# The retention's values as seven products of quarters in place of eight

## The edit

With rows A and weights B cut into quarters (A1x: row tiles 4 to 7, A2x: tiles 0 to 3; the second index of A and the first of B halve k; the second of B halves the columns), the retention's values are computed in Winograd's form of Strassen's algorithm: S1 = A21 + A22, S2 = S1 - A11, S3 = A11 - A21, S4 = A12 - S2; T1 = B12 - B11, T2 = B22 - T1, T3 = B22 - B12, T4 = B21 - T2 in the code's signs. The products are A12.B21, A11.B11, A22.T4, S1.T1, S4.B22, S2.T2 and S3.T3, each of 4 row tiles with 4 steps of k and three matmuls per step, with 512 columns. The sums are made on VectorE in place or in areas that are free by then, and are split anew: the high half on ScalarE (`part_high`), the low half on VectorE (`part_low`), each in two pieces of 128x1024. Sums of rows are made in tiles of 128x512 while `xT_raw` still holds the scaled rows, or from both halves where it doesn't. Two groups of PSUM banks are used, `sums` and `spread` (`chain`); some products go on summing on what is there (`begin=False`). ScalarE copies partial results to `values` (`keep`), and VectorE adds others to them (`join`). B11 and B21 are loaded twice, split directly and as copies for the sums; B12 and B22 once.

```diff
+    WEIGHTS = (2, 3, 0, 1)
+    LATE, EARLY_ROWS = slice(S // 2, S), slice(0, S // 2)
+    PARTS = ("T4", "T1", "S1", "S4", "B22", "S2", "T2", "S3", "T3")
+    PRODUCTS = ("A12.B21", "A11.B11", "A22.T4", "S1.T1", "S4.B22", "S2.T2", "S3.T3")
+    FOLLOWED = (2, 3, 0, 1)
...
+            def load_rows(name, first_k):
+                for h, t in enumerate(rows_of[name]):
+                    sp.wait_ge(summed, row_of(t))
+                    ks = slice(first_k + 2 * h, first_k + 2 * h + 2)
+                    sp.dma_start(in_rows(t), w_rows[:, ks, RV:RV + W]).then_inc(copies_in[name], 16)
+            def load_area(name, area, first_k):
+                sp.wait_ge(full, AHEAD_T)
+                for h in range(2):
+                    ks = slice(first_k + 2 * h, first_k + 2 * h + 2)
+                    sp.dma_start(pair_of(area, h), w_rows[:, ks, RV + W:RV + 2 * W]).then_inc(copies_in[name], 16)
...
+            for n in WEIGHTS:
+                load_w(n)
+            load_area("B12", b12, 0)
+            load_rows("B11", 0)
+            load_area("B22", b22_raw, HK)
+            load_rows("B21", HK)
+            sp.wait_ge(full, done_at("S1.T1"))
             for u, src in enumerate(first_weights(dram, "hgrn")):
                 sp.dma_start(ring_raw[:, u], src).then_inc(kept["asked"]["hgrn"][u], 16)
...
+            def part_high(name, summed_at=None, room=0):
+                if room:
+                    act.wait_ge(full, room)
+                for h in range(2):
+                    if summed_at:
+                        act.wait_ge(sum_ok, sum_at(summed_at.format(h)))
+                    nc.scalar.copy(pair_of(his[name], h), raws[name][h]).then_inc(part_hi_ok, 1)
+            def keep(name, product, j):
+                act.wait_ge(full, done_at(product, j))
+                nc.scalar.copy(out_of(name, j), sums[:, j, :]).then_inc(stored[0], 1)
...
+            keep("C11", "A12.B21", 0)
             high(2)
+            for j in range(1, 4):
+                keep("C11", "A12.B21", j)
+            part_high("T4", "T4 half {}", TT)
+            part_high("T1", "T1 half {}")
+            part_high("S1", "S1 tile 3 step 2")
+            act.wait_ge(part_lo_ok, part_at("T1", 1))
+            for j in range(4):
+                keep("C21", "A22.T4", j)
+            part_high("S4", "S4 half {} step 1", done_at("A11.B11"))
+            act.wait_ge(copies_in["B22"], 32)
+            part_high("B22", None, done_at("A22.T4"))
+            for j in range(4):
+                keep("C22", "S1.T1", j)
+            part_high("S2", "S2 half {} step 1", done_at("S1.T1"))
+            part_high("T2", "T2 half {}")
+            for j in range(4):
+                keep("C12", "S4.B22", j)
+            part_high("S3", "S3 half {} step 2", done_at("S4.B22"))
+            part_high("T3", "T3 half {}")
+            act.wait_ge(part_lo_ok, part_at("T3", 1))
...
+            def part_low(name, room=0):
+                if room:
+                    dve.wait_ge(full, room)
+                for h in range(2):
+                    dve.wait_ge(part_hi_ok, part_at(name, h))
+                    V.tensor_tensor(pair_of(los[name], h), raws[name][h], pair_of(his[name], h).bitcast(F32),
+                                    ALU.subtract).then_inc(part_lo_ok, 1)
+            def first_sum(t):
+                dve.wait_ge(scaled, scaled_at(t, 1))
+                V.tensor_tensor(s1_raw[:, :, t * P:(t + 1) * P], of_tile(raw, t, LEFT), of_tile(raw, t, RIGHT),
+                                ALU.add).then_inc(sum_ok, 1)
+            def first_sum_of_split(t):
+                out = s1_raw[:, :, t * P:(t + 1) * P]
+                V.tensor_tensor(out, of_tile(hT_hi, t, LEFT).bitcast(F32), of_tile(hT_hi, t, RIGHT).bitcast(F32),
+                                ALU.add).then_inc(sum_ok, 1)
+                for n, ks in enumerate((LEFT, RIGHT)):
+                    dve.wait_ge(sum_ok, sum_at(f"S1 tile {t} step {n}"))
+                    V.tensor_tensor(out, out, of_tile(hT_lo, t, ks).bitcast(F32), ALU.add).then_inc(sum_ok, 1)
+            def weight_sums():
+                dve.wait_ge(copies_in["B12"], 32)
+                dve.wait_ge(copies_in["B11"], 32)
+                for h in range(2):
+                    V.tensor_tensor(raws["T1"][h], pair_of(b12, h), raws["T1"][h],
+                                    ALU.subtract).then_inc(sum_ok, 1)
+                dve.wait_ge(copies_in["B22"], 32)
+                dve.wait_ge(full, TT)
+                for h in range(2):
+                    dve.wait_ge(sum_ok, sum_at(f"T1 half {h}"))
+                    V.tensor_tensor(raws["T2"][h], raws["B22"][h], raws["T1"][h], ALU.subtract).then_inc(sum_ok, 1)
+                dve.wait_ge(copies_in["B21"], 32)
+                for h in range(2):
+                    dve.wait_ge(sum_ok, sum_at(f"T2 half {h}"))
+                    V.tensor_tensor(raws["T4"][h], raws["T4"][h], raws["T2"][h], ALU.subtract).then_inc(sum_ok, 1)
+            def second_sums():
+                dve.wait_ge(full, done_at("A11.B11"))
+                for h in range(2):
+                    V.tensor_tensor(raws["S2"][h], raws["S1"][h], half_of_plain(hT_hi, "A11", h),
+                                    ALU.subtract).then_inc(sum_ok, 1)
+                for h in range(2):
+                    dve.wait_ge(sum_ok, sum_at(f"S2 half {h} step 0"))
+                    V.tensor_tensor(raws["S2"][h], raws["S2"][h], half_of_plain(hT_lo, "A11", h),
+                                    ALU.subtract).then_inc(sum_ok, 1)
+            def fourth_sums():
+                dve.wait_ge(part_lo_ok, part_at("S1", 1))
+                for h in range(2):
+                    dve.wait_ge(sum_ok, sum_at(f"S2 half {h} step 1"))
+                    V.tensor_tensor(raws["S4"][h], half_of_plain(hT_hi, "A12", h), raws["S2"][h],
+                                    ALU.subtract).then_inc(sum_ok, 1)
+                for h in range(2):
+                    dve.wait_ge(sum_ok, sum_at(f"S4 half {h} step 0"))
+                    V.tensor_tensor(raws["S4"][h], raws["S4"][h], half_of_plain(hT_lo, "A12", h),
+                                    ALU.add).then_inc(sum_ok, 1)
+            def last_weight_sum():
+                for h in range(2):
+                    V.tensor_tensor(raws["T3"][h], raws["B22"][h], raws["T3"][h], ALU.subtract).then_inc(sum_ok, 1)
+            def third_sums():
+                dve.wait_ge(full, done_at("S1.T1"))
+                for h in range(2):
+                    V.tensor_tensor(raws["S3"][h], half_of_plain(hT_hi, "A11", h), half_of_plain(hT_hi, "A21", h),
+                                    ALU.subtract).then_inc(sum_ok, 1)
+                for n, (name, op) in enumerate((("A11", ALU.add), ("A21", ALU.subtract))):
+                    for h in range(2):
+                        dve.wait_ge(sum_ok, sum_at(f"S3 half {h} step {n}"))
+                        V.tensor_tensor(raws["S3"][h], raws["S3"][h], half_of_plain(hT_lo, name, h),
+                                        op).then_inc(sum_ok, 1)
+            def join(name, src, j):
+                V.tensor_tensor(out_of(name, j), src, out_of(name, j), ALU.add).then_inc(stored[1], 1)
...
             scale(0)
+            diagonal(2)
+            first_sum(0)
             low(0)
             scale(1)
-            diagonal(2)
+            first_sum(1)
             low(1)
-            store(1, ORDER[1][1])
             scale(2)
+            first_sum(2)
             low(2)
+            weight_sums()
+            part_low("T4", TT)
+            first_sum_of_split(3)
+            part_low("T1", done_at("A12.B21"))
+            part_low("S1")
+            second_sums()
+            fourth_sums()
+            last_weight_sum()
+            part_low("S4", done_at("A22.T4"))
+            part_low("B22")
+            for j in range(4):
+                dve.wait_ge(full, done_at("A11.B11", j))
+                dve.wait_ge(stored[0], 4 + j + 1)
+                join("C11", chain(j), j)
+            part_low("S2")
+            part_low("T2")
+            third_sums()
+            part_low("S3")
+            part_low("T3")
+            for place, j in enumerate(FOLLOWED):
+                dve.wait_ge(full, done_at("S2.T2", place))
+                dve.wait_ge(stored[0], 16 + j + 1)
+                join("C12", chain(j), j)
             for u in range(2):
                 dve.wait_ge(kept["hgrn_split"][0], u + 1)
                 V.tensor_tensor(ring_lo[:, u], ring_raw[:, u], ring_hi[:, u].bitcast(F32),
                                 ALU.subtract).then_inc(kept["hgrn_split"][1], 1)
-            weights(2, 0)
-            for j in range(3, TT, 2):
-                weights(2, j // 2)
-                store(1, ORDER[1][j])
-            for j in range(1, TT, 2):
-                store(2, ORDER[2][j])
+            for place, j in enumerate(FOLLOWED):
+                dve.wait_ge(full, done_at("S3.T3", place))
+                join("C21", chain(j), j)
```

(215 more changed lines are left out.)

20 lines of the change are left out of this document (8 added, 12 removed).

## What the kernel has to compute

```python
def rmsnorm(x, g):
    xf = x.astype(jnp.float32)
    y = xf * lax.rsqrt(jnp.mean(xf * xf, axis=-1, keepdims=True) + EPS)
    return (y * g.astype(jnp.float32)).astype(x.dtype)
...
def reference(x, p, mix_norm, w_in, ...):
        h = rmsnorm(x, mix_norm[layer])
        proj = h @ w_in[layer]
        hq, hf, hi, hg, rq, rk, rv, rg, ga, gb = jnp.split(proj, split_at, axis=-1)
        lb = hgrn2_lower_bound(hg_lb_logits, layer)
        ya = hgrn2_mix(hq, hf, hi, hg, lb, hg_norm[layer])
        yb = retention_mix(rq, rk, rv, rg, pos, ret_norm[layer])
        merged = (jax.nn.sigmoid(ga) * (ya @ w_branch_a[layer])
                  + jax.nn.sigmoid(gb) * (yb @ w_branch_b[layer]))
        x = x + merged @ w_out[layer]
        h2 = rmsnorm(x, ffn_norm[layer]).reshape(B * S, D)
        x = x + hier_moe(h2, ...).reshape(B, S, D)
        hp = rmsnorm(x, ple_norm[layer])
        x = x + jax.nn.sigmoid(hp @ w_ple_gate[layer]) * (p[layer] @ w_ple_proj[layer])
    return rmsnorm(x, final_norm)
```

## Baseline

| | before |
|---|---|
| time, median of 3 | 1400.84 us (1399.39 to 1401.0) |
| profiled execution, time | 1400.82 us |
| profiled execution, span | 1399.0 us |
| TensorE matmul busy | 1377.6 us (98%) |
| VectorE busy | 915.6 us (65%) |
| ScalarE busy | 660.9 us (47%) |
| mean granted TensorE clock | 0.996 |

### Its profile

How to read it: one execution, slowest core, us unless ns; L and a number is a source line. 1 busy time by engine, 2 the same in 40 slices (tenths; PEclk the granted TensorE clock), 3 DMA queues, 4 the chain that set the end, 5 groups by cost and what they waited for, 6 DMA issues and landing times. The chain is left out here.

```text
span 1399.0 us, 18836 instructions
## 1 busy us (share of the span) xinstructions
PE 1377.6 (98%) x7501; PEld 1139.7 (81%) x7501; DVE 915.6 (65%) x1277; ACT 660.9 (47%) x873; POOL 77.9 (6%) x71
## 2 busy tenths in 40 slices
PE   9999999999999999999999999999999999999997
PEld 7788878887888888888878888887788888887786
DVE  6720366658776677655573334357899999999675
ACT  7421222213333433433351111256688888889666
POOL 0000000000000000000000000001222222222000
PEclk9999999999999999999999999999999999999999
DMA  9300111016443622133344336315999999995432
GB/s 333 120 1 0 53 31 32 16 32 177 127 123 100 271 60 61 63 113 97 120 139 135 105 105 239 100 76 197 386 418 418 420 414 407 402 381 223 166 136 91
DMA packets 121145, 241.05 MB, mean 172 GB/s; under 512 B 14432, under 2 KB 78560, under 8 KB 106336
## 3 DMA queue, kind: packets, MB, share of 16 engines
q1 hardware_dynamic: 110512, 218.56, 43.3%
q0 software_dynamic: 9248, 16.80, 3.2%
q10 hardware_dynamic: 1296, 4.46, 0.8%
HBM read 208.32 MB, written 44.04 MB: 180 GB/s over the span
## 5 line engine op out<-in xcount | busy, mean ns | idle before, releaser
L1876 DVE TENSOR_TENSOR two_chunk_lo<-two_chunk_raw,two_hi 128x2048 fp32r<-128x2048 f32 x96 | 216.9, 2286 | 18.8 <-ACT two_hi L1872 18.7
L1872 ACT CAST two_hi<-two_chunk_raw 128x2048 fp32r<-128x2048 f32 x96 | 180.9, 1918 | 0.5 <-ACT two_rows L2759 0.5
L3200 PE MATMUL two_banks<-two_hi,two_xT_hi 128*128 128x512 f32 x256 | 102.6, 401 | 1.0 <-DVE two_xT_lo L2326 1.0
L3202 PE MATMUL two_banks<-two_hi,two_xT_lo 128*128 128x512 f32 x256 | 100.1, 391 | 0.0
L3201 PE MATMUL two_banks<-two_chunk_lo,two_xT_hi 128*128 128x512 f32 x256 | 99.9, 390 | 0.0
L1560 ACT CAST mix_w_hi<-mix_w_raw 128x512 fp32r<-128x512 f32 x72 | 44.7, 621 | 104.3 <-DVE mix_w_raw L1668 54.4
L1673 DVE TENSOR_TENSOR mix_w_lo<-mix_w_raw,mix_w_hi 128x512 fp32r<-128x512 f32 x72 | 49.6, 689 | 45.1 <-ACT mix_w_hi L1560 44.7
L3042 PE MATMUL two_banks<-mix_y_hi,mix_w_hi 128*128 128x512 f32 x192 | 75.5, 393 | 2.2 <-PEq L148 2.2
L3043 PE MATMUL two_banks<-mix_y_lo,mix_w_hi 128*128 128x512 f32 x192 | 75.3, 392 | 0.0
L1786 PE MATMUL front_sums<-two_T_hi,mix_w_hi 128*128 128x512 f32 x192 | 75.3, 392 | 0.0
L3044 PE MATMUL two_banks<-mix_y_hi,mix_w_lo 128*128 128x512 f32 x192 | 75.3, 392 | 0.0
(11 more groups left out here) (398 smaller groups left out, 3331.7 us busy)
## 6 DMA issues: line engine op xcount, KB each, us to landing
two_chunk_raw<-w_e SPq DMA_DIRECT2D x102, 1024.0 KB, 13.1
mix_w_raw<-w_in SPq DMA_DIRECT2D x44, 512.0 KB, 3.8
quarter_sums<-two_T_buf_lo SPq DMA_DIRECT2D x32, 256.0 KB, 2.5
sigs<-two_staged SPq DMA_DIRECT2D x8, 1024.0 KB, 4.5
two_sig<-sigs SPq DMA_DIRECT2D x16, 512.0 KB, 4.4
two_r<-results SPq DMA_DIRECT2D x16, 512.0 KB, 5.1
heads_values<-x SPq DMA_DIRECT2D x8, 512.0 KB, 9.8
vals_w_raw<-w_in SPq DMA_DIRECT2D x8, 512.0 KB, 7.0
```

What stands on the lines that cost most here:

```text
L1872: self.nc.scalar.copy(self.high(n)[:], self.raw(n)[:]).then_inc(self.hi_ok, 1)
L1876: self.nc.vector.tensor_tensor(self.low(n)[:], self.raw(n)[:], self.high(n)[:].bitcast(F32), ALU.subtract).then_inc(self.lo_ok, 1)
L3200: nc.tensor.matmul(sums, xT_hi[u][:, k, :], hi[:, cols], start=(k == 0), stop=False)
L3202: mm = nc.tensor.matmul(sums, xT_lo[u][:, k, :], hi[:, cols], start=False, stop=(k == last))
```

## Expected

TensorE was taken as the bound: 48 matmuls fewer give back 10.9 us, waits for VectorE and handoffs take 4.3, net 6.6 us, so 1394.4 us, range 1391.5 to 1398.2 us.

## Timing with the edit

New time over old: 0.9916, so faster.

| | before | after |
|---|---|---|
| time, median | 1400.92 us (1399.39 to 1402.57, 4 executions) | 1389.86 us (1388.32 to 1391.49, 4 executions) |
| ratio | | 0.9916, 95% interval 0.9904 to 0.9929 |
| profiled execution, span | 1399.0 us | 1387.5 us |
| block of the retention's values: VectorE's copy at its start to the first hgrn projection | 55.30 to 142.68: 87.38 us | 55.54 to 132.92: 77.38 us |

The change makes the kernel 11.1 us faster, 0.8%. In the profile 10.0 us of the 11.5 us by which the span shrank come from the block itself, out of the 10.9 us that 48 matmuls are worth.

A forecast was written before the change was run, and what follows sets the result against it.

The forecast's parts named there:

- the count of matmuls: In the retention's values, seven products need 336 matmuls instead of 384; 48 fewer at 0.227 us each give back 10.9 us.
- the 4.3 us of waits: In the retention's values, TensorE waits for VectorE's operands at three places, plus handoffs; this leaves 6.6 of 10.9 us.
- A11.B11, for the last tile's scaling: A11.B11 writes banks the row factors are spread in; VectorE ends near 67.1 us, TensorE arrives at 66.1: 1.0 us lost.
- A22.T4, for T4: T4 needs further sums and low pieces on VectorE: ready at 78.7 us against TensorE's 78.0, 0.7 us lost.
- S4.B22, for S4 and B22: Before S4.B22, VectorE needs 2.2 us for S1's last tile, then 18 pieces: 102.1 us against 100.5, 1.6 us lost.
- handoffs between engines: Handoffs between the engines in the chains before these three products were put at 1 us together.
- the low half of a tile: On VectorE, making the low half of a tile was priced at 1.47 us.
- the gain would reach the end nearly whole: With TensorE busy 98% of the span, the net 6.6 us should reach the kernel's end nearly whole.
- The way to the other side: VectorE pieces take 1.6 us, not 1.18; roughly 28 before S4.B22 add 12 us, ending at 1406 us; slower given 0.06.

## Review

### Why the forecast had the direction right and the size too small

**What the change gains is the count of matmuls, and nearly all of it.** Seven products are 48 matmuls fewer, at 0.227 us from start to start: 10.9 us. The block of the retention's values shrank by 10.0 us, from 87.38 to 77.38. With 48 matmuls added to the changed kernel, whose results nobody reads, the time was 1401.64 us, 1.0008 of before, so the whole gain is that count; with 48 matmuls taken from the old kernel and no sums at all it was 1390.86 us, 0.3 us beside the changed kernel (1391.15 us). This step of the forecast, priced by the distance between starts and not by the 0.39 us that a row shows, was right.

**The step that failed is the 4.3 us of waits that were taken off it.** The forecast took TensorE to stand idle for that long while VectorE makes the new operands, and came to 10.9 - 4.3 = 6.6 us. Against the old kernel with 48 matmuls left out (a block of 76.5 us) the changed block is 0.9 us longer. Term by term:

| wait of TensorE for VectorE | forecast | measured |
|---|---|---|
| A11.B11, for the last tile's scaling | 1.0 us | 0: scaling ended at 66.36 us, TensorE came at 66.77 |
| A22.T4, for T4 | 0.7 us | 0.1 us |
| S4.B22, for S4 and B22 | 1.6 us | 0.7 us |
| handoffs between engines | 1.0 us | none seen apart from these |

The places were the right ones; the sizes were not. The first three terms are the difference of two chains up to S4.B22, counted from VectorE's copy at the start of the block. VectorE's was forecast at 46.8 us (55.3 to 102.1) and took 44.5 (55.54 to 100.05, the end of the last low piece of B22). TensorE's, its waits left out, was forecast at 43.5 us and took 43.9. So 46.8 - 43.5 = 3.3 us of waiting became 44.5 - 43.9 = 0.6, and 0.2 more in the first distances after the two waits. Of the 4.3 us, then, 2.3 were VectorE's chain priced too long, 1.0 the handoffs and 0.4 TensorE's chain priced too short; 0.8 us of waiting were measured.

**VectorE's 2.3 us too many come from adding up the times that rows show.** The 26 rows of its chain add up to 46.0 us, 1.5 more than they took: lines of 2.35 us for two pieces follow each other every 2.27 us, and a scaling of 2.15 us lets the next instruction start after 2.06 where that one doesn't need its result. The overlap had been allowed for on TensorE and was forgotten on VectorE, though a row of the old kernel showed it: a scaling that starts at 67.33 us and takes 2.15, and the next row at 69.40. The Trainium skill, "Perfetto Trace Analysis", section "Optimizing Scalar/DVE Operations", says that part of a VectorE instruction's profiled latency, the write's acknowledgement, overlaps with the next instruction; the trace agrees, with 0.08 us where the next one doesn't need the result of the one before. Another 0.5 us is one price, the low half of a tile: 1.47 us was read from a row whose second piece had waited for ScalarE's cast (start at 70.17 us, the cast ends at 70.14). Without that wait it shows 1.29 us, three times in the new kernel and once in the old:

```profile
61.61 1.29 DVE L508 TENSOR_TENSOR mix_hT_lo<-vals_xT_raw,mix_hT_hi 128x512 fp32r<-128x512 f32 x2
```

The rest, 0.3 us, is rounding of the prices.

**TensorE's 0.4 us too few were left out of the sum.** The first product takes 11.43 us (55.34 to 66.77) and not 10.9, because the four small matmuls that spread the row factors stand in it; the old kernel has four of them in its block too. TensorE's first matmul starts 0.2 us ahead of the copy, which leaves some 0.4. That it came to A11.B11 later than forecast is a part of why it didn't wait there.

**The extra microsecond for handoffs had no row behind it.** ScalarE's casts mostly ran ahead, and VectorE, working in halves, found nearly each of them ready: its idle stretches in front of S4.B22 add up to 0.25 us, the longest 0.11 us for the cast of T4, and they are inside the 44.5 us.

**That the gain would reach the end nearly whole held.** The projections of the hgrn heads, right behind the block, begin 9.8 us earlier (142.68 to 132.92; the block itself began 0.24 us later), the merge of the two branches 9.7 us earlier (721.7 to 712.0 us), the last stage 11.5 us earlier (1297.8 to 1286.3 us).

**The last 1.1 us of the 11.1 most likely belong to the sample, not to the change.** Between 712 and 842 us the profile after gains another 1.6 us on that of before. There the old kernel's execution had a stretch with TensorE partly at half clock, behind a gap of 2.3 us in TensorE's work just before the merge. The new one's had the gap and lacked the stretch; the window of before (granted clock third from the end):

```profile
724.00:728.00 4.00, 4.00 (x14) 3.16 (x13) 4.00 (x4) 4.00 (x5) 0.00 (x0) 0.69 1.03 341
```

A second series of the same changed kernel had an execution with that stretch too, and came out at 1391.15 us against 1400.98, a ratio of 0.9927 (0.9909 to 0.9945). The gap is there in all six profiles of this case, the stretch in four: two of old kernels and two of changed ones. The median of all eight executions of the changed kernel is 1390.44 us, and a gain of 10.0 us lies within both intervals. That the spread is only the clock was not shown: 1.9 us between two executions of the changed kernel arose at full clock.

**The way to the other side was named rightly in kind.** The forecast's strongest case against itself was that VectorE's pieces take 1.6 us instead of 1.18. They took less, 1.14 us from start to start, but the place that it named is the tight one. With eight pieces more in front of S4.B22 the kernel took 1402.68 us, a ratio to before of 1.0014 (1.0004 to 1.0024): VectorE has no slack there, and the gain of 48 matmuls hangs on a chain of 44.5 us that fits TensorE's work to within 0.6 us.

### What to carry to other kernels

Price a chain of instructions on any engine by the distance from start to start of neighbours in a timeline, not by adding up the durations of rows; on a chain of 26 rows the overlap of 0.08 us at most of their borders came to 1.5 us, more than the wait that was left. Look into a row that merges several instructions before using it as a price: it can hold a wait of its own, as 0.18 of 1.47 us did here. When a bound engine's work is traded for work on an idle one, lay both engines' chains side by side up to each handover: the trade here gave 10.0 of 10.9 us because the idle engine's 44.5 us just fitted, and eight instructions more cost all of it. And take a kernel's own scatter into the range before reading a fifth of a per cent as cause.

### What the runs showed of the hardware that was not expected

A long wait of TensorE costs more than its length. With a wait of 9.6 us in the middle of a dense stretch the granted clock fell to 0.50 while TensorE was idle, and the matmuls after it started 0.43 us apart instead of 0.227 until the clock came back, which added 2.6 us. Behind the gap of 2.3 us just before the merge the clock fell in one execution of the changed kernel (0.90 and 0.67 in two neighbouring rows of 4 us) and stayed at 1.00 in another. An estimate of what this costs is 1.7 us, worked out from those two rows (0.10 x 4 + 0.33 x 4), so two executions of one program can differ by that.

On VectorE the overlap of neighbours depends on what the next instruction needs. Independent ones start 0.08 us before the end of the row before; one that needs the result of its predecessor starts 0.03 us after it. Two such steps in a row, on the last tile of S1, have starts 0.72 us apart (77.48 to 78.20), where a 128x512 step whose follower doesn't need it costs 0.60 us (58.41 to 59.01).

The first 55 us of the kernel, which the change doesn't touch, also varied: VectorE's copy at the end of the hgrn values came at 55.30, 55.54, 55.60, 55.34, 55.84 and 57.01 us in six profiles. That is why the block's length, and not its end, was compared.
